# Norm weights broadcast from rows, and the first four products split over two pairs of tiles

## The edit

- The two norm weights are loaded as one row each (8 KB in place of 1 MB). TensorE multiplies a column of ones with each row, and VectorE copies the results from PSUM into the 128-row buffers.
- The four first products run as four half products over tiles 0 and 1 (slots H), then over tiles 2 and 3 (the old slots A, now 256 columns wide). Tiles 2 and 3 are transposed behind the H slots.
- The weight groups 0 and 1 are requested once tile 0 and tile 1 have landed; before, half of group 0 was requested at the start and the rest once tile 3 had landed.
- The second half of tile 3 is copied by ScalarE; the products over tiles 4 to 7 wait for the second half of tile 7 in their middle.
- Six convolution taps that stood ahead of the last three evacuations of group 3 run after the transposes of the memory tiles.
- The squares of chunk 1 move from the V products of chunk 0 to its K products, and their sum moves behind them.

```diff
-            if part == 7 and cg in (0, 2) and n + 1 < NCH:
+            if part == 7 and cg in (0, 2) and 1 <= n and n + 1 < NCH:
                 out.append(("SQ", 8 * (n + 1) + 2 * i + cg // 2))
...
-            if (h, part) == (4, 7) and n + 1 < NCH:
+            if n == 0 and 3 <= h <= 6 and part in (1, 5):
+                out.append(("SQ", 8 + 2 * (h - 3) + part // 5))
+            if (h, part) == ((4, 7) if n > 0 else (7, 3)) and n + 1 < NCH:
                 out.append(("RS", n + 1))
...
+            def on_scalar(t, half):
+                return t % 2 == 0 or (t, half) == (3, 1)
...
-            oslots += [("N", 0), ("N", 1), ("T", 0), ("N", 2), ("N", 3), ("T", 1), ("T", 2), ("T", 3), ("N", 4), ("N", 5)]
+            oslots += [("N", 0), ("N", 1), ("T", 0), ("N", 2), ("T", 1), ("N", 3), ("H", 0), ("H", 1), ("H", 2), ("H", 3), ("T", 2), ("T", 3), ("N", 4), ("N", 5)]
...
-            oslots += [("T", 10), ("T", 11), ("CV", 22, 110)]
+            oslots += [("T", 10), ("T", 11), ("CV", 16, 110)]
...
                     if t == 0:
+                        e.dma_start(out=grow[0][0:1, :], in_=g_rep_d[0:1, :]).then_inc(d_grep, 16)
+                        e.dma_start(out=grow[1][0:1, :], in_=mg_rep_d[0:1, :]).then_inc(d_mg, 16)
+                    if t == 1:
                         e.dma_start(out=ident[:], in_=ident_d).then_inc(d_ident, 16)
                     e.dma_start(out=xb[t % 4][:], in_=tile_src(t)).then_inc(d_xb[t % 4], 16)
-                    if t == 0:
-                        e.dma_start(out=g_rep[:], in_=g_rep_d).then_inc(d_grep, 16)
-                    if t == 7:
-                        e.dma_start(out=mg_rep[:], in_=mg_rep_d).then_inc(d_mg, 16)
...
-                load_half(0, 0)
+                e.wait_ge(d_xb[0], 16)
+                load(0)
+                e.wait_ge(d_xb[1], 16)
+                load(1)
                 e.wait_ge(d_xb[3], 16)
-                load_half(0, 1)
-                for wi in range(1, 5):
+                for wi in range(2, 5):
                     load(wi)
...
+                e.wait_ge(s_cst, 1)
+                for b in range(2):
+                    e.wait_ge((d_grep, d_mg)[b], 16)
+                    for n in range(4):
+                        if b == 1:
+                            e.wait_ge(s_gbe, n + 1)
+                        e.matmul(out=pmo[n][:], lhsT=ones_f[0:1, :], rhs=grow[b][0:1, n * 512:(n + 1) * 512], start=True, stop=True).then_inc(s_gbm, 1)
...
+                    elif slot[0] == "H":
+                        mi = slot[1]
+                        kind, wi, gi, t, qc = accs[mi]
+                        w_t = wb[wbuf[wi]][:].rearrange("p k c -> p (k c)").rearrange("p (t k c) -> p t k c", t=2, k=16)
+                        e.wait_ge(d_wb[wbuf[wi]][t], 16)
+                        if mi == 0:
+                            e.wait_ge(s_gbe, 8)
+                            e.wait_ge(*tr_evac(0, 1))
+                            e.wait_ge(*tr_evac(1, 1))
+                        for k in range(16):
+                            e.matmul(out=pmo[mi][:, 0:256], lhsT=w_t[:, t, k, :], rhs=hTo[:, k, 0:256], start=(k == 0), stop=False, skip_group_check=True)
...
-                            e.wait_ge(*tr_evac(4 * qc + 3, 1))
+                            e.wait_ge(*tr_evac(4 * qc + 3, 0))
...
                             for k in range(16):
+                                if kind == "b" and qc < 2 and k == 8:
+                                    e.wait_ge(*tr_evac(4 * qc + 3, 1))
...
+                                elif mi < 4:
+                                    inst = e.matmul(out=pm_[:, 256:512], lhsT=w_t[:, t, k, :], rhs=hTo[:, k, 256:512], start=False, stop=(k == 15),
+                                                    skip_group_check=True)
...
+                def spread(b, n):
+                    e.wait_ge(s_gbm, 4 * b + n + 1)
+                    e.tensor_copy(out=(g_rep, mg_rep)[b][:, n * 512:(n + 1) * 512], in_=pmo[n][:]).then_inc(s_gbe, 1)
+
+                for n in range(4):
+                    spread(0, n)
...
+                        if t < 2:
+                            spread(1, 2 * t)
+                            spread(1, 2 * t + 1)
...
                             if gi == 1:
                                 n = 3 * t + qc
-                                conv(6 if n == 0 else 10 + 2 * n, 12 + 2 * n)
+                                if n < 3:
+                                    conv(6 if n == 0 else 10 + 2 * n, 12 + 2 * n)
```

More of the change, by code:

```diff
@@ L1 @@
 from contextlib import ExitStack
+import itertools
 import numpy as np
@@ L285, in build_nc @@
             mg_rep = at("mgrep_1", [128, D], F32, A_WK + 20480)
+            grow = [at("grow_1", [128, D], F32, A_XP), at("mgrow_1", [128, D], F32, A_V + 8256)]
             hb = [at(f"hb_{i}", [128, D], BF16, A_X1 + 4096 * i) for i in range(4)]
@@ L317, in build_nc, with tbank @@
             pTt = [pT, [pSm[i][:].bitcast(BF16).rearrange("p (a b) -> p a b", b=128) for i in range(2)]]
+            def tbank(t, half):
+                return pTt[t % 2][half]
+            def on_scalar(t, half):
+                return t % 2 == 0 or (t, half) == (3, 1)
             uflat = uext[:].rearrange("p c j t -> p (c j t)")
@@ L329, in build_nc @@
             s_u2, s_mvone = sem("s_u2"), sem("s_mvone")
+            s_gbm, s_gbe = sem("s_gbm"), sem("s_gbe")
             s_ms, s_mex, s_mpv, s_mrec, s_ym = sem("s_ms"), sem("s_mex"), sem("s_mpv"), sem("s_mrec"), sem("s_ym")
@@ L349, in tr_evac @@
             def tr_evac(t, half):
-                return (s_trA if t % 2 == 0 else s_trV), (t // 2) * 2 + half + 1
+                act = on_scalar(t, half)
+                n = sum(on_scalar(*v) == act for v in itertools.product(range(NTL), range(2)) if v <= (t, half))
+                return (s_trA if act else s_trV), n
             groups = WGROUPS
@@ L593, in p2_tensor @@
                         for half in range(2):
-                            if t > 1:
+                            if t >= 2:
                                 e.wait_ge(*tr_evac(t - 2, half))
@@ L597, in p2_tensor @@
                                 k = half * 8 + kk
-                                inst = e.transpose(out=pTt[t % 2][half][:, kk, :], in_=hb[t % 4][:, k * 128:(k + 1) * 128], identity=ident[:])
+                                inst = e.transpose(out=tbank(t, half)[:, kk, :], in_=hb[t % 4][:, k * 128:(k + 1) * 128], identity=ident[:])
                             inst.then_inc(s_tr, 1)
@@ L699, in p2_scalar @@
                         t = slot[1]
-                        if t % 2 == 0:
-                            for half in range(2):
+                        for half in range(2):
+                            if on_scalar(t, half):
                                 e.wait_ge(s_tr, 2 * t + half + 1)
-                                e.copy(out=tile_dst(t, half), in_=pTt[0][half][:]).then_inc(s_trA, 1)
+                                e.copy(out=tile_dst(t, half), in_=tbank(t, half)[:]).then_inc(s_trA, 1)
                     elif slot[0] == "MS":
@@ L795, in p2_vector @@
                 e.memset(mv[:], 1.0).then_inc(s_mvone, 1)
-                e.wait_ge(d_grep, 16)
+                def spread(b, n):
[3 more added lines that the diff above has]
+                    spread(0, n)
                 cv, lv = Order(s_cv), Order(s_lv)
@@ L818, in p2_vector @@
                         e.wait_ge(s_rcp, t + 1)
-                        if t == 10:
-                            e.wait_ge(d_mg, 16)
+                        e.wait_ge(s_gbe, 4 if t < 10 else 8)
                         e.scalar_tensor_tensor(out=h_[:], in0=x_[:], scalar=s_[:, 2:3], in1=(g_rep if t < 10 else mg_rep)[:],
                                                op0=ALU.mult, op1=ALU.mult).then_inc(s_h, 1)
+                        if t < 2:
+                            spread(1, 2 * t)
+                            spread(1, 2 * t + 1)
                         if t == NTL - 1:
@@ L830, in p2_vector @@
                         t = slot[1]
-                        if t % 2 == 1:
-                            for half in range(2):
+                        for half in range(2):
+                            if not on_scalar(t, half):
                                 e.wait_ge(s_tr, 2 * t + half + 1)
-                                e.tensor_copy(out=tile_dst(t, half), in_=pTt[1][half][:]).then_inc(s_trV, 1)
+                                e.tensor_copy(out=tile_dst(t, half), in_=tbank(t, half)[:]).then_inc(s_trV, 1)
                     elif slot[0] == "MP":
```

## What the kernel has to compute

```python
def rmsnorm(x, g):
    y = x * lax.rsqrt(jnp.mean(x * x, axis=-1, keepdims=True) + EPS)
    return y * g

h = rmsnorm(x, norm_g)
(cv_a, cv_b, cv_gate, fq, fk, fv, f_logit, fox_gate, mq, mem_gate) = split(h @ w_in)
u = cv_a * jax.nn.sigmoid(cv_b)
u = causal_depthwise_conv(u, conv_w, conv_b)          # 31 taps
u = silu(layernorm(u, conv_ln_g, conv_ln_b))
y_conv = (u @ w_conv_pw) * silu(cv_gate)
y_fox = fox_attention(fq, fk, fv, log_sigmoid(f_logit + b_f)) * silu(fox_gate)
mkv = rmsnorm(mem, mem_norm_g) @ w_mem_kv
y_mem = memory_attention(mq, *split(mkv)) * silu(mem_gate)
x = x + concat(y_conv, y_fox, y_mem) @ w_out
return rmsnorm(x, final_g)
```

## Baseline

| what | before |
|---|---|
| time, median of 3 | 1644.82 us |
| profiled execution, its own time | 1647.14 us |
| its span, slowest core | 1645.6 us |
| TensorE busy | 1581.6 us (96%) |
| ScalarE busy | 933.7 us (57%) |
| VectorE busy | 755.3 us (46%) |
| first transposes of TensorE | 19.41 us after the start |
| square of one tile on ScalarE | 1.91 us |
| scaling of one tile on VectorE | 2.35 us |
| copy of half a transposed tile, ScalarE / VectorE | 1.01 / 0.68 us |
| one load of an activation table on ScalarE | 1.28 us |

### Its profile

The page is one execution under the profiler, slowest core; times in us unless marked ns, Lnnn a source line. Parts: engine busy times, 40 slices in busy tenths (PEclk is TensorE's granted clock), DMA queues, the critical chain, the costliest instruction groups (busy, mean ns, idle before and its releaser), DMA issues.

```text
span 1645.6 us, 32819 instructions; the slowest of 8 cores (1636.0 to 1645.6 us)
## 1 busy us (share of the span) xinstructions
PE 1581.6 (96%) x10829; PEld 963.8 (59%) x10968; DVE 755.3 (46%) x1818; ACT 933.7 (57%) x1861; POOL 65.0 (4%) x101
## 2 busy tenths in 40 slices
PE   3899999999999999999999999999999999999997
PEld 2465885455656565656565656566565665665443
DVE  4379996722334444334333433343343433343444
ACT  4633333551877777777676867665564654632432
POOL 1010100030000000000000000000000000001000
PEclk9999999999999999999999999999999999999999
DMA  9998985685505051506060615235162451739442
GB/s 246 243 177 185 199 181 93 125 231 127 139 24 129 27 120 42 128 28 135 27 142 14 159 24 133 47 116 116 40 157 42 118 116 49 143 60 205 174 141 90
DMA packets 51856, 192.97 MB, mean 117 GB/s; under 512 B 8048, under 2 KB 12784, under 8 KB 44144
## 3 DMA queue, kind: packets, MB, share of 16 engines
q0 software_dynamic: 13792, 65.54, 25.5%
q1 hardware_dynamic: 33312, 120.59, 23.4%
q10 hardware_dynamic: 4592, 4.72, 0.8%
HBM read 243.79 MB, written 12.58 MB: 156 GB/s over the span
## 4 chain that ended last, share of the span: by engine, by line
PE 83%; DMA 7%; issue 3%; DVE 3%; ACT 3%; another core or an unknown queue 0%; POOL 0%; DVEq 0%; ACTq 0%; SPq 0%; POOLq 0%
PE pm L1070 24%; PE pm L1056 22%; PE pO L1104 8%; PE pmm L680 8%; PE pS L1091 7%; PE pm L1122 6%; PE pmm L674 5%; DMA xp<-x_all 4%; DMA wv<-w_out 2%; DVE acc L809 1%; DMA xb<-x_own 1%; ACT xp L262 1%; ACT P L1188 1%; PE pmm L683 0%; PE pmm L678 0%
## 5 line engine op out<-in xcount | busy, mean ns | idle before, releaser
L1056 PE MATMUL pm<-wv,xT 128*128 128x384 bf16 (+1 forms) x3072 | 515.6, 310 | 0.3
L1070 PE MATMUL pm<-xT,wk 128*128 128x512 bf16 x1979 | 494.6, 379 | 3.7
L1185 ACT ACTIVATE P<-pS,bdg,rstd 128x128 bf16<-128x128 f32 x512 | 233.1, 456 | 289.5 <-PE pS L1091 191.6
L1056 PEld LDWEIGHTS pm<-wv,xT 128*128 128x128 bf16 x3072 | 285.6, 98 | 117.0
L1070 PEld LDWEIGHTS pm<-xT,wk 128*128 128x128 bf16 x2048 | 184.6, 98 | 148.4
L1188 ACT ACTIVATE P<-pS,bnd,rstd 128x384 bf16<-128x384 f32 (+2 forms) x448 | 264.2, 590 | 0.0
L1104 PEld LDWEIGHTS pO<-V,P 128*128 128x128 bf16 x2304 | 189.4, 98 | 121.7 <-issue 7.4
L1104 PE MATMUL pO<-V,P 128*128 128x129 bf16 x2304 | 256.9, 221 | 2.7 <-DVE P L1283 0.7
L1091 PE MATMUL pS<-qT,KT 128*128 128x384 bf16 (+3 forms) x732 | 236.6, 323 | 4.3 <-ACT P L1188 3.3
L1191 ACT ACTIVATE P<-pS,bnd,rstd 128x384 bf16<-128x384 f32 (+2 forms) x256 | 169.9, 671 | 91.0 <-PE pS L1091 77.6
L1222 DVE CAST KT<-pm 128x512 bf16<-128x512 f32 x128 | 88.4, 691 | 234.8 <-PE pm L1070 232.4
(11 more groups left out here) (141 smaller groups left out, 862.7 us busy)
## 6 DMA issues: line engine op xcount, KB each, us to landing
xp<-x_all SPq DMA_DIRECT2D x128, 512.0 KB, 4.9
xT<-x_t POOLq DMA_DIRECT2D x32, 1024.0 KB, 13.0
wb<-w_pack POOLq DMA_DIRECT2D x44, 512.0 KB, 15.6
xp<-w_in SPq DMA_DIRECT2D x32, 512.0 KB, 7.8
xb<-x_own SPq DMA_DIRECT2D x8, 1024.0 KB, 14.8
xo<-x_own SPq DMA_DIRECT2D x8, 1024.0 KB, 6.2
out<-obuf SPq DMA_DIRECT2D x15, 512.0 KB, 2.7
wv<-w_out POOLq DMA_DIRECT2D x8, 512.0 KB, 21.2
```

The costliest lines, as they stand in the source:

```text
L1056: inst = e.matmul(out=pm[gi % 2][:, 0:w], lhsT=x_[:, k, i * 128:(i + 1) * 128], rhs=wv[:, k, c0:c0 + w], start=(k == 0), stop=(k == 15))
L1070: inst = e.matmul(out=pm[gi % 2][:], lhsT=wk[:, k, h * 128:(h + 1) * 128], rhs=x_[:, k, :], start=(k == 0), stop=(k == 15))
L1185: inst = e.activation(out=P[t % NPB][:, 0:128], in_=pS[t % 2][:, 0:128], func=AF.Exp, bias=bdg[c % 2][:, kt, h:h + 1], scale=r_)
```

## Forecast, written ahead of the run

TensorE, busy for 96% of the span, was taken to bound the kernel, so only its idle time could be won. Sum: 1644.8 + 4 - 3.3 - 1.8, about 1643.7; stated as 1643 us, range 1637 to 1649.

## Measured

About level: a run takes 0.35% more time than it did.

The change makes the kernel slightly slower: 1650.39 us, the median of 8 runs (1648.38 to 1652.22), against 1644.12 us for the kernel before, run beside it. The ratio is 1.0035, with a 95% interval of 1.0024 to 1.0046. In some executions the cores of one die show a lower granted clock and take longer; they are left out of the ratios and, from here on, of the medians, and without its one such execution the kernel before took 1643.68 us. The profiled execution has a span of 1650.5 us on its slowest core, against 1645.6.

The account below looks back on a forecast made before the run.

Parts of the forecast that it names:

- The mechanism of the head: Before the first product over tiles 4 to 7: tile 2's transposes wait behind four half products; head about 4 us longer.
- weights ... start near 9 and end near 35: Head: weights requested after tile 0 (about 7 us) share queues evenly, about 6.5 us each; tile 2's transposes at 36 or 37.
- What comes back behind tile 2: Head, behind tile 2's transposes: half products and the shared evacuation save some 3 us.
- The norm row: Start of the head: the norm weight row saves 4 us for tile 0.
- The convolution taps and the squares of chunk 1: Taps moved behind the last transposes: minus 3.3 us of TensorE waits; squares moved out of ScalarE's way: minus 1.8 us.
- The way to slower that was named: Head: weights' last half after 38 us, ScalarE slips 9 us, only 5 return, about 1649 us; chance of slower 0.19.

## Review

### Why the prediction was wrong

The forecast was 1643 us, no change, between 1637 and 1649; 1650.4 us were measured, against 1643.7 before. Main cause of the slowdown: the transposes of tiles 2 and 3, and all of ScalarE's work behind them, stand in program order behind the two half products of weight group 1, and that group's last half lands only at about 41.7 us. Tile 2's transposes start at 44.85 us in place of 29.00. With the half products of group 1 alone taken out of that place, everything else kept, the kernel took 1638.4 us, 12 us less, and the product over tiles 4 to 7 started at 57.6 us (mean of the cores) in place of 69.7.

- **The mechanism of the head was right, its size wrong.** It was forecast that tile 2's transposes would stand behind the half products and these would wait for weights. The step that failed is "weights ... start near 9 and end near 35": they ended at 41.7 us. Of the 6.7 us between, about 5.7 came from the start and 1.0 from the pace. The first request was made at 10.03 us, since tile 0 landed at about 9.5 and not at 7, and the first weight packet is seen only at about 14.7. From there the two DMA queues shared the engines evenly, as assumed (605 packets of weights, 612 of tiles): 27.0 us for four halves, 6.8 each where 6.5 were assumed. The last half product behind that wait then took 3.17 us, with the granted clock at 0.50 in its first 2 us, where 1 to 2 us had been left for it. Tile 2's transposes thus moved by 16 us and not by 8, and the head, up to the first product over tiles 4 to 7, grew by 11.6 us (mean of the cores) and not by 4.
- **What comes back behind tile 2** came out as said, some 3 us: from the transposes of tile 2 to the product over tiles 4 to 7 it was 29.2 us before and 25.9 after, 3.3 less. The forecast gave the half products and the shared copy of tile 3 as the reason; which of them it was is not shown.
- **The norm row** was to save 4 us for tile 0. Its scaling ended at 19.27 us before and 15.96 after, 3.3 less. Little of it was left at the end of the head: with the rows, the early weights and the old order the product over tiles 4 to 7 started at 57.4 us, against 58.1 before (mean of the cores).
- **The convolution taps and the squares of chunk 1** were to win 3.3 and 1.8 us, 5.1 together. These two alone, put on the kernel before, took it from 1644.2 to 1637.6 us (ratio 0.9960, 0.9943 to 0.9978), and the mean of the cores over all executions from 1637.0 to 1631.8, 5.2 us: the sum was right. That is also what the whole balance asks for: 11.6 us lost in the head less 5.2 is 6.4, and the mean of the cores rose by 6.9. In the traced executions alone the stretches with the two edits won more, 4.1 and 3.6 us. For the squares that is the wait itself, 2.1 us in the mean of the cores, and a cost that the forecast left out: on six of eight cores the granted clock fell behind the wait, and the 88 products there took 20.84 us in place of 19.16.
- **The way to slower that was named** is the one that came: a last half behind 38 us, only some 5 us won back by the later edits, and about 1649 us; the slip was larger, with the first sigmoid 13 us later and not 9. Its chance was put too low, and the range ended where it began.

The early weights as such are not the cause: with them, but without half products, the kernel took 1637.8 us. Nor did holding tiles back help: with tile 4 requested only behind group 1 the weights landed 10 us sooner, at 31.55 us, and the kernel took 1652.2 us, since tile 4 then came late.

### What to carry to other kernels

On an in-order engine, work that waits for a late load must not stand in front of work whose data has landed: filling an idle engine early pays only for operands that are there, and here two of four half products were. Work out the landing time of the last operand from the DMA engines' total load, with everything that will be queued beside it, count from the first packet and not from the request (4.7 us lay between them here), and take the slow side of it into the range. A wait can cost more than its row shows, if the clock falls behind it: look at several cores. A change of several parts is best measured part by part: here two parts that won about 6 us were hidden by one that lost 12.

### What the runs showed of the hardware that was not expected

TensorE's first work ran at little more than half its later pace, in both kernels. The first two rows are of the changed kernel's head: 4 products with one row of operands and 512 f32 columns, as 8 records, and the 16 transposes of tile 0. The next two are of the same timeline later on: 16 transposes, and 2 products of 512 f32 columns with 128 rows, as 4 records. The last is of the kernel before, which has no such products, its first 16 transposes:

```profile
2.97 7.16 PE L611 MATMUL pmm<-grow,onesf 1*128 1x512 f32 x8 [2.97 <-DMA grow<-norm_g_rep]
...
16.89 1.89 PE L623 MATMUL pT<-ident,hb 128*128 128x128 bf16 x16
...
44.85 1.06 PE L623 MATMUL pT<-ident,hb 128*128 128x128 bf16 x16
...
298.90 1.96 PE L695 MATMUL pmm<-mean,onesf 128*128 128x512 f32 x4 [0.82 <-DVE mean L911]
...
19.41 1.87 PE L598 MATMUL pT<-ident,hb 128*128 128x128 bf16 x16 [19.41 <-DVE hb L821]
```

That is about 0.9 us a record against 0.49 for the products, and 1.89 and 1.87 us against 1.06 for the transposes, so the single row of operands alone does not explain it. In the changed kernel TensorE was busy without a gap from 2.97 to 16.96 us, and the work behind was still slow; the half products ran 19 matmuls in 26.3 to 30.3 us and 15 in the 2 us behind. The profile gives the granted clock of all this time as 1.00, the full level of 2.4 GHz, but the pace up to 30.3 us is near that of 34.87 to 36.80 us, where it gives 0.50 (10 matmuls of the same shape in 1.93 us). So in this head the clock column cannot be taken at its word; why it reads 1.00, and why 14 us of one-row products did not raise the pace, was not tried.

The products of the first row cost nothing here: its last copy started at 10.24 us and tile 0's scaling at 13.61. Those of the second row kept TensorE until 16.96 us, so that the transposes of tile 0, whose scaling ended at 15.96, came 0.9 us later. What that is worth at the end of the head was not tried.
